# First two token blocks of the expert stage: selection with the one-hot matrix stationary

**Trace summary.** How to read it: one execution, slowest core, us unless ns; L and a number is a source line. 1 busy time by engine, 2 the same in 40 slices (tenths; PEclk the granted TensorE clock), 3 DMA queues, 4 the chain that set the end, 5 groups by cost and what they waited for, 6 DMA issues and landing times.

```text
span 2354.8 us, 42332 instructions
## 1 busy us (share of the span) xinstructions
PE 1961.6 (83%) x17514; PEld 1071.8 (46%) x17514; DVE 461.8 (20%) x1186; ACT 524.4 (22%) x1066; POOL 312.1 (13%) x607
## 2 busy tenths in 40 slices
PE   5999999999996899997787399999997757845662
PEld 3444455544444455554443244455786324422331
DVE  3113333310023011110000511334213000000002
ACT  3043333300003222221111205334202111101111
POOL 0110000000001333332222200000000312211112
PEclk9999999999996999999999599999998879977776
DMA  9975211132346499899997755121575999999981
GB/s 324 350 276 196 82 64 36 36 125 72 125 178 247 179 404 403 340 405 409 410 411 294 219 186 200 51 72 36 197 303 197 385 413 408 410 413 417 416 330 67
DMA packets 163817, 593.82 MB, mean 252 GB/s; under 512 B 33628, under 2 KB 36116, under 8 KB 147060
## 3 DMA queue, kind: packets, MB, share of 16 engines
q1 hardware_dynamic: 117492, 501.72, 54.8%
q0 software_dynamic: 25408, 48.43, 5.9%
q10 hardware_dynamic: 20800, 41.94, 5.0%
HBM read 558.88 MB, written 36.85 MB: 253 GB/s over the span
## 4 chain that ended last, share of the span: by engine, by line
PE 60%; DMA 26%; SPq 6%; DVE 3%; issue 2%; ACT 2%; POOL 1%; DVEq 0%; POOLq 0%; ACTq 0%
DMA units<-in_w 21%; PE ps L534 19%; PE ps L537 14%; PE ps L817 9%; SPq L425 5%; PE ps L826 5%; PE ps L516 3%; DMA units<-in_w_ada 2%; PE ps L546 2%; PE ps L640 2%; PE ps L657 1%; PE ps L590 1%; PE ps L581 1%; PE ps L611 1%; ACT units L989 1%
## 5 line engine op out<-in xcount | busy, mean ns | idle before, releaser
L817 PE MATMUL ps<-units,expert_block 128*32 128x256 f32 x7808 | 485.5, 402 | 129.7 <-DMA units<-in_w 116.7
L534 PE MATMUL ps<-units 128*128 128x512 f32 (+1 forms) x1408 | 475.1, 499 | 14.8 <-ACT units L989 8.2
L817 PEld LDWEIGHTS ps<-units,expert_block 128*32 128x32 f32 x7808 | 260.0, 115 | 327.0 <-issue 188.1
L537 PE MATMUL ps<-units 128*128 128x512 f32 x800 | 368.9, 600 | 0.0
L534 PEld LDWEIGHTS ps<-units 128*128 128x128 f32 x1408 | 268.0, 191 | 219.7 <-issue 194.3
L826 PE MATMUL ps<-units,expert_block 128*32 128x256 f32 x3904 | 264.4, 416 | 88.7 <-DMA units<-in_w 88.7
L1530 POOL DMA_DIRECT2D expert_out<-output_blocks x256 | 126.9, 496 | 711.3 <-DVE output_blocks L1447 672.3
L537 PEld LDWEIGHTS ps<-units 128*128 128x128 f32 x800 | 143.4, 190 | 159.9 <-issue 157.6
L826 PEld LDWEIGHTS ps<-units,expert_block 128*32 128x32 f32 x3904 | 125.5, 118 | 197.0 <-DMA units<-in_w 99.7
L1518 POOL DMA_INDIRECT dispatched<-units,choice_slots x12 | 11.6, 963 | 1082.3 <-DVE choice_slots L1424 1079.2
L1442 DVE TENSOR_TENSOR expert_block<-expert_block,ps 128x128 f32<-128x128 f32 x122 | 35.1, 287 | 590.2 <-ACT expert_block L1111 590.2
(11 more groups left out here) (173 smaller groups left out, 1294.7 us busy)
## 6 DMA issues: line engine op xcount, KB each, us to landing
units<-in_w SPq DMA_DIRECT2D x128, 2048.0 KB, 25.7
units<-in_w SPq DMA_DIRECT2D x32, 4096.0 KB, 41.3
units<-in_w_in SPq DMA_DIRECT2D x26, 2048.0 KB, 9.1
units<-in_w_ada ACTq DMA_DIRECT2D x20, 2048.0 KB, 11.3
token_blocks<-dispatched POOLq DMA_DIRECT2D x288, 32.0 KB, 6.2
units<-in_w_ada SPq DMA_DIRECT2D x4, 2048.0 KB, 18.2
units<-in_w_bo_gla SPq DMA_DIRECT2D x4, 2048.0 KB, 8.5
units<-in_w_out SPq DMA_DIRECT2D x4, 2048.0 KB, 7.9
```

Of the source, the lines that this page charges most:

```text
L534: mm = nc.tensor.matmul(ps[:, i, 0:N], w[:, k, i * P:(i + 1) * P], src[:, k, 0:N], start=(k == 0), stop=(k == kk - 1), skip_group_check=True)
L537: mm = nc.tensor.matmul(ps[:, BANK[cix, i], :], hTs[l][:, k, i * P:(i + 1) * P], w[:, k, :], start=(k == 0), stop=(k == kk - 1), skip_grou ...
L817: mm = nc.tensor.matmul(ps[32 * q:32 * q + 32, 1 + half, 0:2 * P].rearrange("s (w n) -> s w n", w=2), xbT[:, k % 2, k // 2, :], WG[e % 2][ ...
```

**Timings so far.**

| | before |
|---|---|
| median of the runs | 2357.94 us |
| profiled execution, device time | 2356.35 us |
| its span | 2354.8 us |
| mean granted TensorE clock | 0.916 |
| TensorE busy (matmul) | 1961.6 us, 83% |
| L817, gate and up products | 485.5 us busy, 7808 records |
| L826, down products | 264.4 us busy, 3904 records |
| idle of TensorE ahead of L817, ended by weights from HBM | 116.7 us |
| idle of TensorE ahead of L826, ended by weights from HBM | 88.7 us |
| loads of token blocks (32 KB each) | 288, median 6.2 us to landing |
| chain of waits: L817, L826, weights of experts | 9%, 5%, 21% |

**Task.**

```python
def moe_ffn(h, w_router, b_router, w1, w3, w2):
    aff = jax.nn.sigmoid(h @ w_router)
    sel = aff + b_router
    gscore = lax.top_k(sel.reshape(N, N_GROUPS, EXPERTS_PER_GROUP), 2)[0].sum(-1)
    gbest = jnp.argmax(gscore, axis=-1)
    in_grp = (jnp.arange(N_EXPERTS) // EXPERTS_PER_GROUP)[None, :] == gbest[:, None]
    _, top_idx = lax.top_k(jnp.where(in_grp, sel, -jnp.inf), TOP_K)
    top_w = jnp.take_along_axis(aff, top_idx, axis=1)
    top_w = top_w / jnp.sum(top_w, axis=-1, keepdims=True)
    ...
    def run_block(args):
        tok, e = args
        xb = h_pad[tok]
        return (jax.nn.silu(xb @ w1[e]) * (xb @ w3[e])) @ w2[e]
    ...
```

**Change tried.** The one-hot matrix gets 64 columns, for blocks 0 and 1. It is now the stationary side, 32 columns at a time in four column tiles, and the token rows move, 256 columns each; the result is the block in the form in which Pool's load would bring it. ScalarE copies block 0 to `token_block` and block 1 to slot 1 of `token_blocks`, and TensorE turns block 0 as it does every other. Pool does not load slots 0 and 1 at first, and ScalarE enters its loop without a wait for Pool's loads.

```diff
@@ -37,6 +37,7 @@
 BLK = 32
 MAXB = TOK * 2 // BLK + NE
 SLOTS = 4
+PICKED = 2
 XROWS = (MAXB + 2 * SLOTS) * BLK
 YROWS = (MAXB + SLOTS) * BLK
 RPAD = 128
@@ -191,7 +192,7 @@
         rt = xblk[:, 0:1024]
         wlr = xblk[:, 0:256].rearrange("p (k n) -> p k n", k=KT)
         yblk = sb("output_blocks", [P, SLOTS * 256])
-        hot = yblk[:, 0:256].rearrange("p (c i s) -> p c i s", c=2, s=BLK)
+        hot = yblk[:, 0:512].rearrange("p (c i s) -> p c i s", c=2, s=PICKED * BLK)
         rtmp = yblk[:, 0:1024].rearrange("p (f n) -> p f n", f=2)
         root, inverse = yblk[:, 0:512], yblk[:, 512:1024]
         yg = U[:, 4:6, :].rearrange("p a (b n) -> p (a b) n", b=4)
@@ -199,7 +200,7 @@
         fin = U[:, 7, :].rearrange("p (i n) -> p i n", i=4)
 
 
-        K = sb("constants", [P, 1393])
+        K = sb("constants", [P, 1425])
         ident = K[:, 0:128]
         ones = K[:, 128:256]
         cum = K[:, 256:768].rearrange("p (d a t) -> p d a t", d=2, a=2)
@@ -209,7 +210,7 @@
         cmask = K[:, 1280:1344]
         ramp = K[:, 1344:1360]
         epst = K[:, 1360:1361]
-        places = K[:, 1361:1393]
+        places = K[:, 1361:1361 + PICKED * BLK]
         vrow = U[:, 11, 0:256].rearrange("p (a n) -> p a n", a=2)
         vcol = sb("vector_columns", [P, 128 + 24])
         csil = sb("silu_c", [P, KT, 32])
@@ -273,8 +274,8 @@
             "sums", "exps", "factors", "kdecT", "kdec_copied", "att", "att_masked", "delta", "state", "out", "out_copied"))
         g_root, g_silu, g_gated, g_t, g_tc_act, g_tc_dve = (sem("gla_" + n) for n in (
             "root", "silu", "gated", "out_turned", "turned_copied_act", "turned_copied_dve"))
-        r_hot, r_lg, r_aff, r_aT, r_nat, r_natc, r_sel, r_rank, r_slot = (sem("route_" + n) for n in (
-            "places", "logits", "affinities", "affinities_turned", "turned", "copied", "selection", "ranks", "slots"))
+        r_hot, r_pick, r_pickc, r_lg, r_aff, r_aT, r_nat, r_natc, r_sel, r_rank, r_slot = (sem("route_" + n) for n in (
+            "places", "picked", "picked_copied", "logits", "affinities", "affinities_turned", "turned", "copied", "selection", "ranks", "slots"))
         moe = [{n: sem(f"{n}_{l}") for n in (
             "x_here", "x_cur", "xT_ps", "xT_sb", "gu_ps", "silu", "h_sb", "hT_ps", "hT_sb", "y_ps", "y_sb", "y_room", "scattered")}
                for l in range(DEPTH)]
@@ -487,7 +488,7 @@
                     load_expert(l, 1, 2)
                 sp.wait_ge(met, met_at(l, "route"))
                 sp.wait_ge(m["scattered"], 16 * 2 * q_tiles(l))
-                sp.wait_ge(m["xT_ps"], 1)
+                sp.wait_ge(r_pick, PICKED * (l + 1))
                 if l == 0:
                     load_half(l, 1, 0, 1)
                 else:
@@ -868,12 +869,14 @@
                     pe.sem_inc(m[name], AHEAD[name])
                 pe.wait_ge(r_hot, l + 1)
                 pe.wait_ge(r_natc, QT0[l] + NQ)
-                for k in range(KT):
-                    c0 = k % 2 * P + k // 2 * BLK
+                for b in range(PICKED):
                     for i in range(NQ):
-                        mm = nc.tensor.matmul(ps[:, 0, c0:c0 + BLK], h2ns[l][:, i, k * P:(k + 1) * P], hot[:, 0, i, :],
-                                              start=(i == 0), stop=(i == NQ - 1), skip_group_check=True)
-                mm.then_inc(m["xT_ps"], 1)
+                        for q in range(4):
+                            mm = nc.tensor.matmul(ps[32 * q:32 * q + 32, 5 + 2 * b, 0:256], hot[:, 0, i, b * BLK:(b + 1) * BLK],
+                                                  h2ns[l][:, i, 256 * q:256 * q + 256],
+                                                  start=(i == 0), stop=(i == NQ - 1), skip_group_check=True)
+                    mm.then_inc(r_pick, 1)
+                turn_block(0)
                 for e in range(NE):
                     b1 = pe.value_load(blocks[0:1, 0, e:e + 1], min_val=1, max_val=MAXB)
                     b0 = pe.value_load(blocks[0:1, 1, e:e + 1], min_val=0, max_val=MAXB)
@@ -1100,8 +1103,10 @@
                     act.wait_ge(m["x_here"], b + 1)
                     nc.scalar.activation(xcur[:, :], xblk[:, bass.ds(b % SLOTS * 256, 256)], ACT.Copy).then_inc(m["x_cur"], 1)
 
-                act.wait_ge(m["x_here"], 1)
-                act.sem_inc(m["x_cur"], 1)
+                act.wait_ge(r_pick, PICKED * l + 1)
+                nc.scalar.activation(xcur[:, :], ps[:, 5, 0:256], ACT.Copy).then_inc(m["x_cur"], 1)
+                act.wait_ge(r_pick, PICKED * l + 2)
+                nc.scalar.activation(xblk[:, 256:512], ps[:, 7, 0:256], ACT.Copy).then_inc(r_pickc, 1)
                 total = act.value_load(blocks[0:1, 0, NE - 1:NE], min_val=1, max_val=MAXB)
                 with act.Fori(0, total) as b:
                     load_table(7, ACT.Silu)
@@ -1424,8 +1429,9 @@
                     ins = nc.vector.tensor_copy(slot[:, 0:NQ, c_], R(912 + 4 * c_, NQ))
                 ins.then_inc(r_slot, 1)
                 for c_ in range(2):
-                    ins = nc.vector.tensor_tensor(hot[:, c_, 0:NQ, :], places.rearrange("p (a s) -> p a s", a=1).to_broadcast([P, NQ, BLK]),
-                                                  over(R(912 + 4 * c_, NQ), BLK), ALU.is_equal)
+                    ins = nc.vector.tensor_tensor(hot[:, c_, 0:NQ, :],
+                                                  places.rearrange("p (a s) -> p a s", a=1).to_broadcast([P, NQ, PICKED * BLK]),
+                                                  over(R(912 + 4 * c_, NQ), PICKED * BLK), ALU.is_equal)
                 link(ins)
                 nc.vector.tensor_tensor(hot[:, 0, 0:NQ, :], hot[:, 0, 0:NQ, :], hot[:, 1, 0:NQ, :], ALU.add).then_inc(r_hot, 1)
                 meet(dve, met_at(l, "route"))
@@ -1517,6 +1523,8 @@
                     for c_ in range(2):
                         pool.indirect_dma_start(xbuf, bass.IndirectOffsetOnAxis(slot[:, i, c_:c_ + 1], 0), h2ns[l][:, i, :], None,
                                                 ).then_inc(m["scattered"], 16)
+                pool.wait_ge(r_pickc, l + 1)
+                pool.sem_inc(m["x_here"], PICKED)
                 pool.wait_ge(met, met_at(l, "route"))
                 pool.wait_ge(m["scattered"], 32 * NQ)
 
@@ -1530,11 +1538,8 @@
                         pool.dma_start(ybuf[bass.ds(b * BLK, BLK), 256 * q:256 * q + 256],
                                        yblk[32 * q:32 * q + 32, 256 * s:256 * s + 256]).then_inc(y_stored[l][s], 16)
 
-                for s in range(SLOTS):
+                for s in range(PICKED, SLOTS):
                     load_x(s, s)
-                for s in range(2):
-                    pool.wait_ge(x_landed[l][s], 64)
-                    pool.sem_inc(m["x_here"], 1)
                 total = pool.value_load(blocks[0:1, 0, NE - 1:NE], min_val=1, max_val=MAXB)
                 rounds = (total + (SLOTS - 1)) // SLOTS
 
@@ -1544,8 +1549,7 @@
                     pool.wait_ge(m["x_cur"], b + 1)
                     load_x(b + SLOTS, s)
 
-                    after, wrap = (s + 2) % SLOTS, (s + 2) // SLOTS
-                    pool.wait_ge(x_landed[l][after], 64 * r + 64 * (1 + wrap))
+                    pool.wait_ge(x_landed[l][(s + 2) % SLOTS], 64 * r + 64)
                     pool.sem_inc(m["x_here"], 1)
 
                     pool.wait_ge(m["y_sb"], b + 1 + AHEAD["y_sb"])
@@ -1562,7 +1566,7 @@
                     for s in range(SLOTS):
                         slot_step(r, s, False)
                 for s in range(SLOTS):
-                    pool.wait_ge(x_landed[l][s], 64 * rounds + 64)
+                    pool.wait_ge(x_landed[l][s], 64 * rounds + 64 * (s >= PICKED))
                     pool.wait_ge(y_stored[l][s], 64 * rounds)
 
                 nc.gpsimd.tensor_tensor(waited[:, l:l + 1], ones[0:1, 0:1], ones[0:1, 0:1], ALU.mult)
@@ -1575,8 +1579,8 @@
 
 def constants():
 
-    k = np.zeros((P, 1393), np.float32)
-    k[:, 1361:1393] = np.arange(BLK)
+    k = np.zeros((P, 1425), np.float32)
+    k[:, 1361:1361 + PICKED * BLK] = np.arange(PICKED * BLK)
     p, t = np.arange(P)[:, None], np.arange(P)[None, :]
     same = p // CH == t // CH
     k[:, 0:128] = p == t
```

**After the run.** The edit saved 0.84% of the run time.

The kernel after took 2339.07 us (median of four runs, 2337.38 to 2341.35), beside 2358.19 us for the kernel before in the same comparison. The ratio is 0.9916, with a 95% interval of 0.9903 to 0.9930: 19 us faster, between 16.5 and 22.9.

What follows compares the result with a forecast made beforehand. The prediction took the entry into layer 0's experts, held by Pool's loads and selection, as the bound: 2357.9 - 11.5 (layer 0) - 0.6 (dropped loads) = 2345.8 us; it predicted 2345.5, 8 times in 10 between 2341 and 2351.

Steps and rivals of the forecast that it cites:

- the selection of both blocks takes 7.3 us: Layer 0 entry: 32 matmuls (64 records) at the half clock take 7.3 us; gate and up start near 758.8, 5.5 us earlier.
- nothing then waits for Pool: Layer 0, after the first 96 records of gate and up: no wait for Pool remains; block 1 begins 11.5 us earlier.
- Block 2's load: Layer 0: Pool loads block 2 near 775, it is wanted only around 784, so that load does not bind.
- The step that failed is the clock: Layer 0: first 96 gate and up records take up to 10.5 us at half clock, to 769.2; block 1 near 775.5.
- the clock might stay low: Block 0: four-column-tile matmuls leave the clock at half and a new wait delays entry; about 2360 us, slower given 0.03.
- TensorE gains some 4 us in layer 1: Layer 1 entry: TensorE gains some 4 us, but DMA engines are already full (1.04) and w2 of expert 1 awaits scatters.
- only the dropped loads count there: Layer 1: the only gain is from the dropped token loads, 0.25 MB, about 0.6 us.

**Why the prediction was wrong in its size, and right in its way.**

The main cause of the measured 19 us: in layer 0 the second block of the experts starts 17.3 us earlier (786.84 before, 769.58 after). Neither of the first two blocks waits any more for a load that Pool may start only after all scatters, the selection is shorter, and TensorE is back at its full clock before the first block. Everything behind it in layer 0 is released by TensorE's progress through expert 0 and moves along: w2 of expert 2 was asked for 17.3 us earlier. Experiments split the gain. With no wait for either block, but block 0 selected as before, the kernel took 2349.72 us, which is 9.4 us less than before by the ratio; block 1 was selected in the new form there, so part of this is the clock, which was back for gate and up (5.35 us for the first 96 records). The rest, some 9 to 10 us, is the shorter selection of block 0, which pays only when the waits are gone: with the waits kept, the kernel with the new selection took 2360.01 us against 2359.42.

These lines are from the timeline of the kernel before (start us, duration us, engine, line, operation; in brackets the idle time before it and what ended it):

```profile
776.06 1.28 ACT L971 ACT_TABLE_LOAD   x1 [33.34 <-POOLq L1537]
...
778.09 0.47 PE L516 MATMUL ps<-constants,expert_block 128*128 128x128 f32 x1 [5.61 <-DVE expert_block L1442]
...
786.84 5.36 PE L817 MATMUL ps<-units,expert_block 128*32 128x256 f32 x96
...
809.83 0.38 SPq L435 DMA_DIRECT2D units<-in_w  x1
```

And these from the kernel after:

```profile
769.58 5.36 PE L818 MATMUL ps<-units,expert_block 128*32 128x256 f32 x96
...
792.57 0.38 SPq L436 DMA_DIRECT2D units<-in_w  x1
```

Before, ScalarE's first work in its loop was released by Pool, and TensorE stood until ScalarE and VectorE had done their part. The lines at 809.83 and 792.57 are SyncE's requests for w2 of expert 2.

From the start of the selection to the start of block 1 passed 37.39 us before (749.45 to 786.84) and 19.32 us after (750.26 to 769.58). The 18.07 us between them divide so:

- Selection, turn and copies up to gate and up: 14.86 us before, 7.92 after, so 6.9 us.
- The pause of TensorE behind the first 96 records (772.49 to 778.09), in which ScalarE waited for Pool's slot 0: 5.6 us, gone.
- The clock: the first 96 records took 8.18 us and take 5.39, and the rest of the block, from the first turn to block 1, took 8.75 us and takes 6.08. Together 5.5 us.

The selection itself starts 0.8 us later in the trace of after (the wider one-hot matrix, and a later start of the stage), which leaves 17.3.

Point by point:

- That the selection of both blocks takes 7.3 us and gate and up start near 758.8 was near: 6.52 us, and 758.18. The price came from 32 records of the same shape at the half clock; the clock rose before the last of them.
- That nothing then waits for Pool was right, and it is what lets the shorter selection count. With ScalarE's wait alone taken out the kernel took 2353.07 us, held by the wait for block 1. With only block 0 selected, in the new form, and no wait for it, it took 2355.24. Block 2's load did not bind either: ScalarE copied that block at 777.35 without an idle time before it.
- The step that failed is the clock. The prediction said that the first 96 records of gate and up take up to 10.5 us at the half clock, to 769.2, and put block 1 at 775.5. They took 5.39 us and ended at 763.6, and block 1 began at 769.76 in the view that the prediction used. This one term is 5.1 of the 5.7 us between forecast and measured start; the earlier gate and up is the other 0.6. The forecast of the whole, 2345.5 us, is 6.4 above the 2339.07 measured, so this term is most of that as well. The kernel before had already run these 96 records in 8.18 us, with the clock rising on the way, so 10.5 was above even that. And its trace had two signs, which the windows below show: the clock was 0.50 all through the old selection, and it was 1.00 from 770 on, after gate and up had begun at 764.31. The new selection has the shape of gate and up, but the prediction only weighed that the clock might stay low.

The windows of the kernel before (us, busy by engine with records, granted clock, DMA share, GB/s):

```profile
754.00:757.00 3.00, 3.00 (x16) 3.00 (x15) 0.00 (x0) 0.00 (x0) 2.09 (x4) 0.50 1.01 414
757.00:760.00 3.00, 3.00 (x16) 3.00 (x15) 0.00 (x0) 0.00 (x0) 0.89 (x1) 0.50 1.03 421
...
767.00:770.00 3.00, 3.00 (x36) 1.44 (x32) 0.00 (x0) 0.00 (x0) 2.89 (x6) 0.50 0.82 268
770.00:773.00 3.00, 2.48 (x48) 1.17 (x40) 0.00 (x0) 0.00 (x0) 3.00 (x7) 1.00 1.09 453
```

With block 0 selected in the old form and block 1 in the new one, and no wait for Pool, the clock was 0.50 through 13.83 us again and rose only after the selection of block 1 had begun.

- That TensorE gains some 4 us in layer 1, and that yet only the dropped loads count there, 0.6 us, held in kind and not in size. Counted from the store with which SyncE puts the tokens aside at the start of the stage, w2 of expert 2 was asked for at 44.6 us before and 36.5 after, 8.2 us earlier and not 4. The w2 of the last expert was asked for at 445.7 and 444.8, which leaves 0.9 us. In the four other kernels the last request came at 445.6 to 447.9, so 0.9 us is within what this stage varies by, and no run shows the 0.6 us of the loads by itself. The DMA engines were full (share 1.04) on both sides, and what TensorE gained early was lost again in waits for weights: over the whole kernel its idle time ahead of gate and up that weights ended rose from 116.7 to 128.8 us.
- The sum with the measured terms, 17.5 in layer 0 (the request for w2 of expert 2, counted from the store of the tokens) and 0.9 in layer 1, is 18.4 us; the interval of the measurement is 16.5 to 22.9. The two profiled executions differ by only 16.3 us. The part between the reload of the stored tokens at the end of layer 0's experts and their next store in layer 1, which the change does not touch, took 537.0 us in the trace of before and 538.9 to 540.1 us in the five others; that trace had a short one there.

The Trainium skill, in "TensorEngine Tiling (Array Packing)", section "Performance Considerations", has the change as a recipe: with a moving side of 32 columns, swap the two operands and tile the columns four ways. The traces agree: one block in layer 0 took 13.83 us in the old form and 3.64 us in the new one, a factor of 3.8.

In "TensorE: Matmul & The Clock Gate", section "Part 1: The HAM clock gate", the Trainium skill says that the array runs at half rate after idling and at the full rate once it has been kept busy. The pauses here agree (40 records of down took 3.66 and 4.50 us behind pauses of 3.1 and 13.5 us, and 2.37 us without one). The old selection does not: it left records without a gap for 13.83 us and stayed at 1.2 GHz, in the trace of before and in the two runs that kept it for block 0. The measurement decides.

**What to carry to other kernels.**

Where several waits stand one behind the other, taking out the first gives only the distance to the second; here one wait gave 5 us, and both blocks' loads together with the shorter selection gave 19. Put the earliest start of the next block beside every input that it needs, and look for the one that comes last after each edit.

A matmul's price includes what it does to the clock of those behind it: ask of the trace not only how long a group ran but at which granted clock it left the engine. And ask whether the DMA engines have room for an earlier request: the same edit gave 17 us in layer 0, where they were nearly idle behind the entry (share 0.09), and 0.9 us, within the spread of that stage, in layer 1, where they were full (1.04).

**What the runs showed of the hardware that was not expected.**

- The form of a matmul went with the clock that followed. Through the old selection (128x128 float32 stationary, 32 columns moving) the granted clock was 0.50 for all 13.83 us, in three kernels. Behind the start of the new form (32 columns stationary, 256 moving) it rose within 3 to 6 us: in 752 to 755 with a start at 749.30 (mean 0.82), in 755 to 757 with a start at 750.26 (0.72) and with one at 751.63 (0.79). Which property of the form does it was not tried.
- The clock can fall back soon after it rose: with the new form alone and the waits kept it was 0.82 in 752 to 755 and 0.50 in 757 to 759, so that the first 96 records took 7.08 us. The same program without the wait for block 0 had 5.39, with pauses of the same length between selection and gate and up. One or two microseconds of this gain are therefore not sure from one program to the next.
- Arriving sooner at a wait made the kernel no faster. With block 0 selected in the new form and block 1 still loaded, TensorE paused for 13.5 us, where it paused for 3.1 us with the old selection; behind the longer pause the down products took 0.8 us more and gate and up 0.6 us more.

The windows in which the clock rose and had fallen again, of the kernel with the new form alone and the waits kept:

```profile
752.00:755.00 3.00, 1.38 (x14) 0.26 (x6) 0.42 (x1) 0.38 (x1) 2.39 (x3) 0.82 0.99 392
...
757.00:759.00 2.00, 2.00 (x27) 0.99 (x20) 0.00 (x0) 0.00 (x0) 0.77 (x1) 0.50 1.03 416
```
